# Gate sums of a chunk: one mask as the stationary tile for four heads, masked gates as 512 moving columns in two parts

## The edit

The lower mask of a chunk is no longer the moving operand. The upper mask, rounded once to float32r by ScalarE, is the stationary tile for all four heads; the lower mask times the gates moves as 512 columns. So that float32r keeps the sum, the gates are split into a rounded part (g_hi) and its remainder (g_lo), two more steps of VectorE's gate chain. ScalarE multiplies the lower mask by the rounded part, in four operations a chunk, GpSimd by the remainder, in one operation where it made the upper mask times the gates before. TensorE adds both products in PSUM. The chunk of 16 steps keeps float32 operands. The upper mask times the gates is still wanted for the last two chunks' outputs, and GpSimd now makes it there, behind the ticks.

```diff
@@ -144,7 +144,7 @@
 BA_BANK = (5, 4, 4)
 O_BANK, OT_BANK = (6, 3), (7, 5)
 
-N_GATE2, N_GATE3, N_GATE4 = 24, 28, 29
+N_GATE2, N_GATE3, N_GATE4 = 26, 30, 31
 N_SET = 10
 LAG_S = dict(TICK_STEPS)["e8"]
 MIX_JOB = JOBS.index(("wo", 0))
@@ -275,7 +275,7 @@
         return start
 
     T4 = H * P * 4
-    SMALL = 6144
+    SMALL = 6528
     r_con = region(C_END * 4)
     r_vec = region(V_END * 4)
     r_small = region(SMALL)
@@ -313,6 +313,7 @@
     bar = small("gate_raw", NC, 2 * H)
     gate = {n: small(n, NC, H) for n in ("tb", "nbeta", "hbeta", "xa", "ax", "y", "den", "rec", "sr", "s2", "poly", "g",
                                          "gc", "gl", "glc", "egc", "ekt", "egl", "nsb", "kss", "rk", "rk2", "nb2")}
+    g_hi, g_lo = small("g_hi", NC, H, dt=F32R), small("g_lo", NC, H)
     ea = small("exp_a_log", H)
     onh = small("half_onorm", 1)
     oq = {n: small("o_" + n, 2, H) for n in ("qe", "os", "v", "f")}
@@ -340,9 +341,12 @@
     kn = at("k_rows", r_y, NC, H, P)
     yb = r_y + NC * T4
     gi = at("g_steps", yb, 2, H, P)
+    gj_hi = at("g_below_hi", yb, 2, H, P, dt=F32R)
+    gj_lo = at("g_below_lo", yb + 4 * T4, 2, H, P, dt=F32R)
     dec = at("decay", yb + 2 * T4, 2, H, P)
     ksq = at("k_squares", yb + 6 * T4, H, P)
-    assert 7 * T4 + NC * T4 <= KD * NX * 4
+    up_r = at("up_rounded", yb + 7 * T4, P, dt=F32R)
+    assert 7 * T4 + NC * T4 + P * 4 <= KD * NX * 4
     an = at("minus_a", r_an, NC, H, P)
     w_over_a = at("w_over_a", r_an, 4, D)
     assert 4 * D * 4 <= CH * T4
@@ -445,6 +449,7 @@
     hist_done, tap_done, conv_done, tanh_done, kv_out, tail_done = (sem(n) for n in (
         "hist_done", "tap_done", "conv_done", "tanh_done", "kv_out", "tail_done"))
     k_turned, ksq_done, kss_done, rk_done, vk_done = (sem(n) for n in ("k_turned", "ksq_done", "kss_done", "rk_done", "vk_done"))
+    up_rounded, gj_done, gj_act = (sem(n) for n in ("up_rounded", "gj_done", "gj_act"))
     gi_done, kk_done, dec_done, kr_done, an_done = (sem(n) for n in (
         "gi_done", "kk_done", "dec_done", "kr_done", "an_done"))
     ba_f_out, ba_turned, solve_s = (sem(n) for n in ("ba_f_out", "ba_turned", "solve_s"))
@@ -701,15 +706,21 @@
                     done.then_inc(k_turned, 1)
                 if 0 <= t - 1 < NC:
                     c, n = t - 1, rows(t - 1)
-                    pe.wait_ge(gi_done, c + 1)
+                    pe.wait_ge(gj_done, c + 1)
+                    pe.wait_ge(gj_act, c + 1)
                     if c:
                         pe.wait_ge(dec_done, c)
                     else:
                         pe.wait_ge(dve_gate, N_GATE3)
                         pe.wait_ge(ba_out, 2)
-                    for h in range(H):
-
-                        mm(ps[0:n, 7, h * P:h * P + n], gi[0:n, c % 2, h, 0:n], low[0:n, 0:n], start=True, stop=True)
+                        pe.wait_ge(up_rounded, 1)
+                    if n == P:
+                        mm(ps[:, 7, :], up_r[:, :], gj_hi[:, c % 2, :, :], start=True, stop=False)
+                        mm(ps[:, 7, :], up_r[:, :], gj_lo[:, c % 2, :, :], start=False, stop=True)
+                    else:
+                        to = ps[0:n, 7, :].rearrange("p (h c) -> p h c", h=H)[:, :, 0:n]
+                        mm(to, up[0:n, 0:n], gj_hi[0:n, c % 2, :, 0:n].bitcast(F32), start=True, stop=False)
+                        mm(to, up[0:n, 0:n], gj_lo[0:n, c % 2, :, 0:n].bitcast(F32), start=False, stop=True)
                     if c >= 2:
                         pe.wait_ge(an_done, c - 1)
                     for h in range(H):
@@ -822,6 +833,7 @@
                 c, n, q = CH - 1 + e, rows(CH - 1 + e), ocols(e)
                 decay, score = job_of["decay", e], job_of["score", e]
                 pe.wait_ge(an_done, NC)
+                pe.wait_ge(gi_done, e + 1)
                 pe.wait_ge(*released[before(decay)])
                 b = bank_of(decay)
                 if n == P:
@@ -1048,8 +1060,21 @@
                 act.wait_ge(conv_done, 3 * f + 3)
                 fn(th[:, :], acc[:, :], ACT.Tanh, scale=0.5).then_inc(tanh_done, 1)
 
+            def g_below(t):
+
+                n = rows(t)
+                if t >= 2:
+                    act.wait_ge(kk_done, t - 1)
+                for h in range(H):
+                    done = nc.scalar.mul(gj_hi[0:n, t % 2, h, 0:n], low[0:n, 0:n], g_hi[0:n, t, h:h + 1].bitcast(F32))
+                done.then_inc(gj_act, 1)
+
             def tick(t):
+                if t == 0:
+                    act.wait_ge(dve_gate, N_GATE2)
+                    nc.scalar.copy(up_r[:, :], up).then_inc(up_rounded, 1)
                 if t < NC:
+                    g_below(t)
                     c, n = t, rows(t)
                     act.wait_ge(k_turned, c + 1)
                     if c:
@@ -1299,6 +1324,8 @@
                     gate_step(scalar(g["xa"], g["xa"], 0.0, -0.5, ALU.max, ALU.mult))
                     gate_step(tensor(g["poly"], g["xa"], g["poly"], ALU.subtract))
                     gate_step(both(g["g"], g["poly"], 2.0, ea[:, None, :].to_broadcast([P, NC, H]), ALU.mult, ALU.mult))
+                    gate_step(nc.vector.tensor_copy(g_hi[:, :, :], g["g"]))
+                    gate_step(tensor(g_lo[:, :, :], g["g"], g_hi[:, :, :].bitcast(F32), ALU.subtract))
                     gate_step(scalar(g["nbeta"], g["tb"], -0.5, -0.5, ALU.mult, ALU.add))
                     gate_step(scalar(g["hbeta"], g["tb"], 0.25, 0.25, ALU.mult, ALU.add))
                     gate_step(scalar(onh[:, :], vec[:, V_ON:V_ON + 1], 0.5, None, ALU.mult))
@@ -1669,13 +1696,16 @@
                         pool.wait_ge(dve_gate, N_GATE2)
                     if t >= 2:
                         pool.wait_ge(kk_done, t - 1)
-                    tensor(gi[0:n, t % 2, :, 0:n], every(up, n), per_row(gate["g"], n, t, n), ALU.mult).then_inc(gi_done, 1)
+                    tensor(gj_lo[0:n, t % 2, :, 0:n], every(low, n), per_row(g_lo, n, t, n), ALU.mult).then_inc(gj_done, 1)
                     pool.wait_ge(rk_done, 3 * t + 1)
                     tensor(gate["rk"][0:n, t, :], gate["kss"][0:n, t, :], halfs[0:n, 0:H], ALU.pow).then_inc(vk_done, 1)
 
             def solving(part):
                 if part == 0:
                     pool.wait_ge(an_done, NC)
+                    for c in (CH - 1, CH):
+                        n = rows(c)
+                        tensor(gi[0:n, c % 2, :, 0:n], every(up, n), per_row(gate["g"], n, c, n), ALU.mult).then_inc(gi_done, 1)
                     pool.wait_ge(kv_out, 2 * KV)
                     nc.gpsimd.memset(ivs_n[:, :, :], 0.0).then_inc(set_up, 1)
```

## The computation

```python
g = -jnp.exp(a_log) * jax.nn.softplus(a_raw + dt_bias)
gc = jnp.cumsum(g, axis=-1)
diff = gc[..., :, None] - gc[..., None, :]
decay = jnp.exp(jnp.where(incl, diff, -jnp.inf))
kk = jnp.einsum('bhnik,bhnjk->bhnij', k, k)
A = jnp.where(strict, kk * decay * beta[..., :, None], 0.0)
```

## Where the time went without the edit

| what | value |
|---|---|
| time, median of 3 runs | 504.0 us (503.68 to 530.64) |
| profiled execution: span of its slowest core | 500.8 us |
| TensorE busy, share of the span | 448.1 us, 89% |
| VectorE, ScalarE, GpSimd busy | 344.8, 194.2, 227.8 us |
| 112 to 161 us, busy of 49 us: TensorE, VectorE | 49.0, 44.1 us |
| granted clock, 100 to 112 us and 112 to 161 us | 0.75, 1.00 |
| 24 products of L616 at 102.11 us, in the chain | 5.73 us |
| three taps of a convolution (L1324) on VectorE at 130.18 and at 162.80 us | 4.67, 4.12 us |
| square of a chunk's keys (L1057) on ScalarE, mean | 0.60 us |

### Profiler output for the unedited kernel

How to read it: one execution, slowest core, us unless ns; L and a number is a source line. 1 busy time by engine, 2 the same in 40 slices (tenths; PEclk the granted TensorE clock), 3 DMA queues, 4 the chain that set the end, 5 groups by cost and what they waited for, 6 DMA issues and landing times.

```text
span 500.8 us, 10217 instructions; the slowest of 8 cores (497.0 to 500.8 us)
## 1 busy us (share of the span) xinstructions
PE 448.1 (89%) x3385; PEld 432.2 (86%) x3385; DVE 344.8 (69%) x579; ACT 194.2 (39%) x356; POOL 227.8 (45%) x231
## 2 busy tenths in 40 slices
PE   0679999599999999799999998997899999999893
PEld 0679899599999999699999877996899999999893
DVE  1991478879897888855555456678678777676562
ACT  3730232133533233113131222244667666545540
POOL 3951222615461255198562003137588776442330
PEclk9997999979999999999999999989699999999997
DMA  7810111011030578454121273627567767677731
GB/s 217 293 44 0 44 44 43 0 44 43 0 128 24 189 276 272 147 169 128 43 86 43 86 257 128 211 85 224 181 241 243 251 253 253 215 232 241 228 137 47
DMA packets 21775, 72.52 MB, mean 145 GB/s; under 512 B 2904, under 2 KB 4060, under 8 KB 21724
## 3 DMA queue, kind: packets, MB, share of 16 engines
q1 hardware_dynamic: 21724, 71.87, 43.2%
HBM read 70.69 MB, written 1.17 MB: 143 GB/s over the span
## 4 chain that ended last, share of the span: by engine, by line
PE 46%; DVE 23%; DMA 8%; issue 8%; POOL 6%; ACT 6%; SPq 2%; DVEq 1%; ACTq 0%; POOLq 0%
PE ps L616 13%; PE ps L907 6%; DMA w_ring<-w_units 5%; PE ps L927 4%; POOL hidden L1775 4%; DVE hidden_sq L1563 3%; DMA kv_raw<-w_kv 3%; DVE inv_rows L1378 2%; DVE inv_part L1376 2%; PE ps L647 2%; PE ps L901 2%; POOL w_lo L1739 2%; ACT w_hi L1121 2%; DVE acc L1324 2%; DVE w_lo L1482 2%
## 5 line engine op out<-in xcount | busy, mean ns | idle before, releaser
L616 PE MATMUL ps<-x_hi,kv_hi 128*128 128x348 f32 (+1 forms) x192 | 64.9, 338 | 19.5 <-DVE kv_lo L1223 12.7
L1739 POOL TENSOR_TENSOR w_lo<-w_ring,w_hi 128x1024 fp32r<-128x1024 f32 x24 | 58.0, 2415 | 48.5 <-ACT w_hi L1121 43.3
L1121 ACT CAST w_hi<-w_ring 128x1024 fp32r<-128x1024 f32 x68 | 70.9, 1047 | 13.4 <-DMA w_ring<-w_units 13.3
L1482 DVE TENSOR_TENSOR w_lo<-w_ring,w_hi 128x1024 fp32r<-128x1024 f32 x44 | 62.7, 1432 | 18.1 <-ACT w_hi L1121 18.0
L927 PE MATMUL ps<-h_scaled,w_hi 128*128 128x288 f32 x256 | 67.2, 350 | 3.8 <-DVE h_scaled L1491 2.4
L927 PE MATMUL ps<-hidden,w_hi 128*128 128x288 f32 x256 | 66.2, 348 | 2.9 <-POOL w_lo L1739 2.7
L907 PE MATMUL ps<-xn,w_ring 128*128 128x144 f32 (+1 forms) x512 | 66.8, 288 | 2.0 <-DVE o_pt L1449 1.9
L907 PEld LDWEIGHTS ps<-xn,w_ring 128*128 128x128 f32 x512 | 64.4, 190 | 2.6 <-issue 2.5
L616 PE MATMUL ps<-x_lo,kv_hi 128*128 128x348 f32 (+1 forms) x192 | 63.1, 328 | 0.0
L616 PE MATMUL ps<-x_hi,kv_lo 128*128 128x348 f32 (+1 forms) x192 | 63.0, 328 | 0.0
L928 PE MATMUL ps<-hidden,w_lo 128*128 128x144 f32 x256 | 58.4, 233 | 0.0
(11 more groups left out here) (269 smaller groups left out, 868.1 us busy)
## 6 DMA issues: line engine op xcount, KB each, us to landing
w_ring<-w_units SPq DMA_DIRECT2D x108, 512.0 KB, 4.5
x_raw<-x_t SPq DMA_DIRECT2D x8, 520.0 KB, 10.9
kv_raw<-w_kv SPq DMA_DIRECT2D x8, 512.0 KB, 3.4
w_over_a<-w_units SPq DMA_DIRECT2D x4, 512.0 KB, 4.7
kv_raw<-w_units SPq DMA_DIRECT2D x2, 512.0 KB, 3.2
x_res<-x_t SPq DMA_DIRECT2D x1, 576.0 KB, 5.5
y_t<-y_sb SPq DMA_DIRECT2D x2, 288.0 KB, 2.3
w_over_hi<-w_units SPq DMA_DIRECT2D x1, 512.0 KB, 3.2
```

The costliest lines, as they stand in the source:

```text
L616: done = mm(ps[:, bank, 0:b - a], y[:, s, w], x[:, k, a:b], start=(k == 0 and n == 0), stop=(k == KD - 1 and n == 2))
L1121: nc.scalar.copy(sw_hi[m % NSPLIT][:, :], slot_of(n)).then_inc(hi_act, 1)
L1482: tensor(sw_lo[m][:, :], slot_of(n), sw_hi[m][:, :].bitcast(F32), ALU.subtract).then_inc(lo_dve, 1)
L1739: tensor(sw_lo[m][:, :], slot_of(n), sw_hi[m][:, :].bitcast(F32), ALU.subtract).then_inc(lo_pool, 1)
```

## Forecast, written ahead of the run

TensorE looked like the limit from 112 to 161 us, but VectorE's timeline without waits let at most 1.0 us of its saving through: -1.0 + 0.6 + 1.2 + 0.5 = +1.3 us, so 505.3 us, range 502.8 to 506.8.

## Timing with the edit

Change in run time: +0.91%.

The changed kernel is slower by a little: the ratio to the kernel before is 1.0091, with an interval of 1.005 to 1.0133, which is 4.6 us of 504.0. The median of its five runs is 514.16 us (507.97 to 529.36), but in three of them some cores were disturbed, and the comparison rests on the other two, 507.97 and 508.58 us. The profiled execution spans 506.4 us on its slowest core (501.5 to 506.4 us; before 497.0 to 500.8).

What follows compares the result with a forecast made beforehand.

Steps and rivals of the forecast that it cites:

- TensorE's saving: Gate sums, 112 to 161 us: eight full chunks give back about 3.4 us of TensorE; at most 1.00 us reaches the end.
- The two gate steps: VectorE, ahead of the step releasing the gate stage: new steps take over the waits, old two follow at 0.3 us each: +0.6 us.
- VectorE stalls 1.2 us ahead of the first reduction: From 110.65 us: ScalarE's rounded mask, four scalings (1.44 us) and square (0.60 us) delay the first chunk's squares: +1.2 us.
- GpSimd's late mask products: Two products beside the last convolution's taps, where a neighbour cost 0.55 us (4.67 against 4.12): +0.5 us.
- the predicted part: Sum of the saving and three costs, with VectorE's chain up to the solve deciding: -1.0 + 0.6 + 1.2 + 0.5 = +1.3 us.
- the 1.0 us that VectorE's wait for the last product had allowed: VectorE's wait for TensorE at 160.70 us, ahead of last convolution and solve: the most an earlier TensorE wins, 1.00 us.
- a remote way to 519 us: Gaps in TensorE lower its clock as after 88 us; eight units at that price, about 519 us; slower by over 2%: 0.03.
- the priced costs: Costs at the start of the ticks: VectorE's two added gate steps, +0.6 us, and its stall for ScalarE's squares, +1.2 us.

## Afterwards

### Why the prediction was wrong: the sum ended at the solve

The forecast was 505.3 us, slower by 1.3; 4.6 us slower was measured, outside the range of 502.8 to 506.8. The direction held; the sum stopped too early, and of its terms up to the solve one missed.

- **TensorE's saving doesn't reach the end: held.** Two products of 512 columns take 0.55 us with their turn-over where eight of 128 took 0.89. VectorE runs without a wait for TensorE up to the last product, and TensorE then waits 1.39 us for VectorE where it waited 0.46.
- **The two gate steps cost 0.6 us: held.** From the step behind g to half_onorm, the step that releases TensorE's gate stage, it is 5.5 us in place of 4.9. The two new steps take 2.47 and 2.20 us beside GpSimd's work, and the two steps behind them, which were the long ones before the change (2.19 us for one of them), take 0.18 each. The Trainium skill ("SBUF — State Buffer", section "Who interferes with whom") says that VectorE and GpSimd share a pair of ports as an exclusive lock, and that the one that comes second waits for the whole instruction of the other. The trace agrees with that: the first new step, 36 columns, started at 94.22 us, 0.25 us behind a GpSimd step of 2.68 us, and ended within 0.05 us of it.
- **VectorE stalls 1.2 us ahead of the first reduction: held, in part by luck.** It waits 1.33 us for ScalarE's squares, and not at all where ScalarE's rounding and first scalings were moved ahead. But the squares were done at 111.35 us and the reduction started at 111.88: some 0.36 us of the wait is a late start of VectorE's own, of the kind told of below, which the forecast did not have.
- **GpSimd's late mask products cost 0.5 us in the last convolution: missed.** Its three taps took 4.19 us against 4.12, so 0.07.

The stretch from half_onorm to the solve's first step grew by less than 0.1 us on the mean of the cores (69.97 to 70.03), and with the gate steps the predicted part comes to 0.7 us, not 1.3. In a variant of the changed kernel that splits the gates behind half_onorm, and has ScalarE's rounding and first scalings where it idled and 83 idle copies in its program, that stretch was 69.3 us, 0.7 shorter than before: so much the change gives there when its costs are out of the way, within the 1.0 us that VectorE's wait for the last product had allowed.

**The step that failed** is the silent one: the sum took all that lies behind the solve as unchanged, and gave TensorE's clock a part only as a remote way to 519 us, within the ticks. From the solve's first step to the last scaled row of the output projection the kernel after takes 186.9 us on the mean of its cores, 2.6 us more than the 184.4 of the kernel before. With the 0.7 us ahead of the solve that is 3.3 of the 4.6 us; the rest stays open (below).

**The main cause**, the largest part of the 4.6 us that the runs show, is TensorE's clock. It fell to the lower of its two levels (0.50, 1.2 GHz) on more cores behind the ticks: near 162, 210 and 312 us on 5, 8 and 4 of 8 cores, where the kernel before shows 0, 2 and 2. What a fall costs can be read from 56 core records, the 8 cores of seven kernels: the two of the change and five variants of them. The first finished tile of the inverse (t_t) came 48.2 us or more after the solve's start on all cores with a fall near 210 us, and 46.9 to 47.3 us on all but one of the others; part of this is made up further on. From the last step of the state chain (s_chain, the running state from chunk to chunk) to the last turned output tile (o_t) it was 18.8 to 19.2 us with a fall near 312 us, and 17.5 without one. The falls near 162 us cost nothing up to the solve: in the changed kernel half_onorm to the solve's first step took 70.01 to 70.05 us with and without them.

Over the whole way from the solve's first step to the first row tile behind the output projection (h), the six cores of the kernel before without a fall near 210 or 312 us took 161.9 us, and all eight 162.6. The kernel after took 164.3. The variant just told of, with the priced costs hidden and 83 idle copies, had no fall at the three places and took 162.1. By that the falls were worth 2.2 us in the kernel after (164.3 against 162.1) and 0.7 before (162.6 against 161.9): 1.5 us of the loss. A fall near 210 us alone costs less: with 45 idle copies in the kernel before, this way took 162.0 to 162.3 us on the four cores that fell only there, 161.2 to 162.0 on the three without a fall, and 164.5 on the one that fell near 312 us too.

That variant without the falls had a ratio of 1.0000 [0.9973, 1.0026], clear of the changed kernel's 1.0091 [1.005, 1.0133]. Hiding the costs alone left 1.0057 [1.003, 1.0083] and the copies alone 1.0056 [1.0035, 1.0077]; these overlap the interval of the changed kernel, so that either alone gives back a part is likely and not shown.

**The late start ahead of the gap near 210 us.** The change makes ScalarE's program 45 entries longer, which moves a late start of about 0.3 us onto ScalarE's copy ahead of the late score products, those of the last two chunks' outputs; TensorE's gap there grows from 0.23 to 0.52 us. The clock fell behind the long gap on 20 of 24 cores, behind the short one on 9 of 32. So the gap goes with a fall more often, but it is neither needed nor enough: the kernel before with 45 idle copies has the long gap, falls near 210 us on 5 cores, and a ratio of 1.0006; near 312 us only one of its cores fell. The Trainium skill ("TensorE: Matmul & The Clock Gate", section "What's actually happening") says that the clock is gated by how busy the array has lately been, on a count that doesn't start with the kernel. The records agree in that the same 0.23 us gap was followed by a fall on some cores and not on others. Which shift in time brings the gaps of the changed kernel to where the clock falls was not settled; a fall near 162 us came behind a wait of 1.4 us in the changed kernel and did not come behind the same wait with the costs hidden and the copies added.

**Late starts of their own.** A smaller part is not the clock. VectorE's program is 4 entries longer, and a step of the state chain now starts 0.35 us later behind the product it waits for. VectorE's timeline, before and then after; the wait for the same product is 2.48 and 2.83 us:

```profile
280.46 1.12 DVE L1437 SCALAR_TENSOR_TENSOR s_chain<-s_chain,egl,ps 128x128 f32<-128x128 f32 x4 [2.48 <-PE ps L817]
```

```profile
281.75 1.12 DVE L1464 SCALAR_TENSOR_TENSOR s_chain<-s_chain,egl,ps 128x128 f32<-128x128 f32 x4 [2.83 <-PE ps L828]
```

Behind the output projection the eight scaled rows (h_scaled) take 0.8 us longer (21.8 to 22.6). ScalarE's timeline there, before and then after:

```profile
341.78 0.41 ACT L1178 ACTIVATE h_scaled<-h,vec 128x144 fp32r<-128x144 f32 x1 [0.38 <-DVE h L1551]
...
343.90 0.42 ACT L1178 ACTIVATE h_scaled<-h,vec 128x144 fp32r<-128x144 f32 x1 [0.60 <-DVE h L1551]
...
346.93 0.42 ACT L1178 ACTIVATE h_scaled<-h,vec 128x144 fp32r<-128x144 f32 x1 [1.50 <-DVE h L1551]
```

```profile
344.80 0.42 ACT L1203 ACTIVATE h_scaled<-h,vec 128x144 fp32r<-128x144 f32 x1
...
349.16 0.41 ACT L1203 ACTIVATE h_scaled<-h,vec 128x144 fp32r<-128x144 f32 x1 [2.83 <-DVE h L1578]
...
350.79 0.42 ACT L1203 ACTIVATE h_scaled<-h,vec 128x144 fp32r<-128x144 f32 x1
```

Before, the fourth of these rows fell on a late start of ScalarE's (341.78). ScalarE's next cast and GpSimd's product behind it came later too, VectorE's step went first, and the next two rows were done 5.15 us on (346.93). Without the late start GpSimd goes first, VectorE's step waits for it, and they take 5.99 us (344.80 to 350.79). VectorE's step in the kernel after, meeting GpSimd and alone:

```profile
346.79 2.27 DVE L1578 SCALAR_TENSOR_TENSOR h<-wo_part,x_res 128x144 f32<-128x144 f32 x1
...
350.39 0.31 DVE L1578 SCALAR_TENSOR_TENSOR h<-wo_part,x_res 128x144 f32<-128x144 f32 x1
```

The kernel before with 45 idle copies shows 0.5 of the 0.8 us by itself, 22.3 us for the eight rows. The changed kernel with 83 copies, which bring ScalarE's late starts back to their old places, took 22.1; what makes the other 0.3 us was not looked into.

**What stays open:** the MLP behind these rows took 1.2 us more on the mean of the cores (142.4 to 143.6). But single cores of the kernel before lie between 140.1 and 144.1 us there, and the mean differed by 1.7 us between two kernels with the same instructions there (142.4, and 140.7 with one wait more in TensorE's program), so no part of the change is shown in it. With 0.7 us up to the solve and 2.6 behind it, it would make up about the rest of the 4.6. Why the clock falls on more cores also stays open.

### What to carry to other kernels

Don't end the sum at the first place where the saving is absorbed: an engine that waits a little more, or a program that is a few dozen instructions longer, shifts every later meeting of engines, and here 2.6 us were lost behind the solve, against 0.7 us ahead of it. Where TensorE is busy nine tenths of the span with short gaps, count on how many cores its clock falls, stage by stage, before and after, and price the falls by cores with and without one: here they made 1.5 us of the loss. And take added set-up steps off the order of the critical engines first: that shortened the way from the gate stage to the solve by 0.7 us, and with 83 idle copies to move ScalarE's late starts as well the changed kernel was no slower than the one before.

### What the runs showed of the hardware

- On ScalarE and VectorE an instruction that had to wait starts some 0.3 us later than elsewhere where it stands at one of certain places of the program, 128 entries apart, counted with the waits. ScalarE's copy ahead of the late score products stood at such a place in the changed kernel: it started 0.37 us behind its release in place of 0.08, on all 8 cores, and with 83 idle copies ahead of it the late start was gone. VectorE's step of the state chain started 0.51 us behind its release in place of 0.16, also on all 8. The Trainium skill ("Advanced Engine Details and Errata", section "ISA Cache") gives lines of 256 instructions, and only two of them. For the late starts the spacing measured here, 128 entries, decides; that they come from these lines no run shows.
- Such a late start can also help: taken away from the fourth scaled row, it set VectorE behind GpSimd, and a step of 0.31 us took 2.27.
- GpSimd's scaling of the mask, 512 columns, took 1.04 us at 99.98 us, just ahead of a step of VectorE's, and 2.02 us in the tick at 123.11 us, where TensorE waited 1.47 us for it.
- The clock's fall is no steady property of a kernel's stage: in the kernel before, the same program fell near 210 us on 2 of 8 cores and near 312 us on the same two; the changed kernel with both the costs hidden and the copies added fell on none at these places.
